# Moving the convolution's output product ahead of its gate in a two-layer transformer kernel

**Trace summary.** One profiled execution on the slowest core, in us unless ns is written; L12 is line 12 of the kernel. 1 busy time (PEld: TensorE's weight loads), 2 busy tenths in 40 slices (PEclk: granted clock), 3 DMA queues, 4 the chain that ended last, 5 costly groups with the idle time before them and its releaser, 6 DMA issues. The chain is left out here.

```text
span 2280.0 us, 27476 instructions
## 1 busy us (share of the span) xinstructions
PE 2207.2 (97%) x10008; PEld 1757.7 (77%) x10008; DVE 1023.3 (45%) x1645; ACT 676.4 (30%) x894; POOL 934.9 (41%) x712
## 2 busy tenths in 40 slices
PE   7999999999999999999999999996999988999999
PEld 5787777888888768877788888875867676888887
DVE  3577235555454646933446455475263334111111
ACT  4123443312213312244332212233255323212221
POOL 3454324444444444423344444442322212544444
PEclk9999999999999999999999999997999898999999
DMA  4222122333333332221133333331211102222322
GB/s 169 90 97 93 56 74 74 111 134 135 131 134 112 111 103 89 93 74 58 72 111 139 118 137 124 128 120 59 78 70 56 55 19 74 93 93 96 107 93 92
DMA packets 35235, 220.98 MB, mean 97 GB/s; under 512 B 5172, under 2 KB 5556, under 8 KB 9400
## 3 DMA queue, kind: packets, MB, share of 16 engines
q1 hardware_dynamic: 27696, 189.80, 23.8%
q10 hardware_dynamic: 7432, 29.74, 3.9%
HBM read 214.54 MB, written 2.10 MB: 95 GB/s over the span
## 5 line engine op out<-in xcount | busy, mean ns | idle before, releaser
L304 POOL TENSOR_TENSOR w_lo<-w_raw,w_hi 128x512 fp32r<-128x512 f32 x708 | 934.7, 1351 | 1331.9 <-ACT w_hi L728 1331.8
L321 PE MATMUL ps<-a_hi,w_hi 128*128 128x512 f32 (+1 forms) x1600 | 629.5, 393 | 2.1 <-POOL w_lo L304 2.1
L323 PE MATMUL ps<-a_hi,w_lo 128*128 128x512 f32 (+1 forms) x1600 | 623.2, 390 | 0.0
L322 PE MATMUL ps<-a_lo,w_hi 128*128 128x512 f32 (+1 forms) x1600 | 623.1, 389 | 0.0
L728 ACT ACTIVATE w_hi<-w_raw 128x2048 fp32r<-128x2048 f32 x177 | 339.1, 1916 | 880.8 <-PE ps L323 854.4
L321 PEld LDWEIGHTS ps<-a_hi,w_hi 128*128 128x128 f32 (+1 forms) x1600 | 297.1, 186 | 85.9 <-issue 20.7
L323 PEld LDWEIGHTS ps<-a_hi,w_lo 128*128 128x128 f32 (+1 forms) x1600 | 297.0, 186 | 67.1
L322 PEld LDWEIGHTS ps<-a_lo,w_hi 128*128 128x128 f32 (+1 forms) x1600 | 297.3, 186 | 63.7
L321 PE MATMUL ps<-b_hi,w_hi 128*128 128x512 f32 x816 | 326.3, 400 | 4.6 <-POOL w_lo L304 2.4
L322 PE MATMUL ps<-b_lo,w_hi 128*128 128x512 f32 x816 | 323.4, 396 | 0.0
L323 PE MATMUL ps<-b_hi,w_lo 128*128 128x512 f32 x816 | 323.3, 396 | 0.0
(11 more groups left out here) (236 smaller groups left out, 2230.7 us busy)
## 6 DMA issues: line engine op xcount, KB each, us to landing
w_raw<-in_weights SPq DMA_DIRECT2D x177, 1024.0 KB, 4.8
v<-in_ada ACTq DMA_DIRECT2D x24, 1024.0 KB, 4.8
x<-in_x_in SPq DMA_DIRECT2D x2, 1024.0 KB, 11.1
out<-x SPq DMA_DIRECT2D x8, 256.0 KB, 2.1
bias<-in_mult_bias ACTq DMA_DIRECT2D x1, 640.0 KB
cs_rope<-in_rope ACTq DMA_DIRECT2D x1, 512.0 KB, 8.2
g<-q ACTq DMA_DIRECT2D x16, 32.0 KB, 2.2
g<-k ACTq DMA_DIRECT2D x16, 32.0 KB, 2.0
```

The costliest lines, as they stand in the source:

```text
L304: last = nc.gpsimd.tensor_tensor(w_lo[:, s, piece], w_raw[:, s, piece], f32(w_hi[:, s, piece]), ALU.subtract)
L321: nc.tensor.matmul(o, wh, hi(kt), start=kt == 0, stop=False)
L322: nc.tensor.matmul(o, wh, lo(kt), start=False, stop=False)
L323: last = nc.tensor.matmul(o, wl, hi(kt), start=False, stop=kt == depth - 1)
```

**Timings so far.**

- time, median of 3 runs: 2281.97 us (2281.96 to 2285.09)
- profiled execution: its own time: 2281.97 us
- profiled execution: span of the core: 2280.0 us
- mean granted clock of TensorE in it: 0.985
- TensorE matmuls busy (share of the span): 2207.2 us (97%)
- VectorE busy: 1023.3 us (45%)
- ScalarE busy: 676.4 us (30%)
- GpSimd busy: 934.9 us (41%)

**Computes.**

```python
for l in range(2):
    u = rmsnorm(x, norm_mix[l])
    proj = u @ w_in[l]
    q, k, v, iq, ik, iw, cB, cC, ch, g = jnp.split(proj, offsets, axis=-1)
    ...
    y_attn = dsa_attention(q, k, v, iq, ik, iw) @ w_attn_out[l]               # top-k keys, 8 heads
    y_conv = (cB * short_conv(cC * ch, conv_w[l])) @ w_conv_out[l]            # 512 -> 1024
    gates = jax.nn.sigmoid(g.reshape(B, T, N_BRANCH, D))
    merged = gates[:, :, 0] * y_attn + gates[:, :, 1] * y_conv
    x = x + merged @ w_mix_out[l]
    u = rmsnorm(x, norm_mlp[l])
    x = x + jnp.square(jax.nn.relu(u @ w_mlp_up[l])) @ w_mlp_down[l]
```

**Change tried.** The blocks of YCONV move ahead of G1: its slots are now 28 to 31, and G1 takes 32 to 39. The first block of YCONV is now computed like that of YATT, with `tile_pair` over all four PSUM banks at once: it waits for the four banks, and then for `cy_split` at each of the four depth steps. ScalarE copies each tile of YCONV from PSUM to `yc`, and VectorE's `gated_conv` (from PSUM) becomes `gate_finish` (in SBUF), one a slot in slots 33 to 40, each ahead of the slot's read of the gate. The splits of the attention heads' output for YATT move from slots 40, 41, 42, 46 to 34, 38, 42, 46. The number and the shapes of the matmuls stay as they are.

```diff
--- before.py
+++ after.py
@@ -33,7 +33,7 @@
 
 BLK = 2048
 
-B_IQ, B_IK, B_Q, B_K, B_V, B_CONV, B_G1, B_YCONV, B_G0, B_YATT, B_MIX, B_MLP = 0, 1, 2, 4, 6, 8, 14, 18, 20, 24, 26, 30
+B_IQ, B_IK, B_Q, B_K, B_V, B_CONV, B_YCONV, B_G1, B_G0, B_YATT, B_MIX, B_MLP = 0, 1, 2, 4, 6, 8, 14, 16, 20, 24, 26, 30
 LAYER_BLOCKS = B_MLP + 8 * CHUNKS
 
 C_QA, C_KA, C_VA, C_IF, C_QM, C_KM, C_VM, C_OG, C_OUT, C_FF = 0, 2, 4, 6, 7, 9, 11, 13, 15, 19
@@ -59,8 +59,7 @@
 LOGIT_SLOT = 7
 TOPK_SLOT = [s for s in range(11, 30) if s not in (18, 19, 25)]
 HEAD_SLOT = 30
-GATE_SLOT = [*range(2 * B_G1, 2 * B_YCONV), *range(2 * B_G0, 2 * B_YATT)]
-Y_SLOT = [40, 41, 42, 46]
+Y_SLOT = [34, 38, 42, 46]
 
 
 K_ROT, K_ID, K_ONES, K_HALF, K_N = 0, 128, 256, 384, 512
@@ -171,6 +170,7 @@
         cy_split = sem("cy_split")
         gate_ready = sem("gate_ready")
         gate_tanh = sem("gate_tanh")
+        yc_ready = sem("yc_ready")
         scores_done = sem("scores_done")
         masked = sem("masked")
         exps_done = sem("exps_done")
@@ -453,18 +453,20 @@
                         for u in range(2):
                             token_tile(L, t + u, s, [(2 * u, 0), (2 * u + 1, 256)], 0, 256)
                             beside(L, t + u)
-                    elif B_YCONV <= j < B_G0 or B_YATT <= j < B_MIX:
-                        if j == B_YATT:
+                    elif B_YCONV <= j < B_G1 or B_YATT <= j < B_MIX:
+                        if j in (B_YCONV, B_YATT):
                             for u in range(4):
                                 pe.wait_ge(bank_free[(t + u) % 4], nth(L, LAYER_TILES // 4, (t + u) // 4))
+                            split = cy_split if j == B_YCONV else y_split
                             tile_pair([ps[(t + u) % 4][:, :] for u in range(4)], s, (y_hi, y_lo),
-                                      lambda kt: pe.wait_ge(y_split, nth(L, AT, kt)), depth=AT)
+                                      lambda kt: pe.wait_ge(split, nth(L, AT, kt)), depth=AT)
+                            if j == B_YCONV:
+                                beside(L, 2 * j)
+                                beside(L, 2 * j + 1)
                             continue
-                        if j == B_YCONV:
-                            pe.wait_ge(cy_split, nth(L, AT, AT - 1))
                         for u in range(4):
                             tile(L, t + u, s, AT, u * P, y_hi, y_lo)
-                            if u % 2 and j < B_G0:
+                            if u % 2 and j < B_G1:
                                 beside(L, 2 * j + u // 2)
                     else:
                         src = (b_hi, b_lo) if j >= B_MIX else (a_hi, a_lo)
@@ -809,7 +811,7 @@
                     last.then_inc(bank_free[b], 1)
                     if s == 2 * B_CONV - 1:
                         act.drain().then_inc(v_ready, 1)
-                if 2 * B_CONV <= s < 2 * B_G1 and (s - 2 * B_CONV) % 6 >= 4:
+                if 2 * B_CONV <= s < 2 * B_YCONV and (s - 2 * B_CONV) % 6 >= 4:
                     i = 2 * ((s - 2 * B_CONV) // 6) + s % 2
                     act.wait_ge(cy_ready, nth(L, AT, i))
                     nc.scalar.activation(y_hi[:, i, :], g[:, 6 + s % 2, :], ACT.Copy).then_inc(cy_hi, 1)
@@ -822,8 +824,8 @@
                     exps(L, h)
                 if s in Y_SLOT:
                     y_high(L, Y_SLOT.index(s))
-                if s in GATE_SLOT:
-                    i = GATE_SLOT.index(s)
+                if 2 * B_G1 <= s < 2 * B_YATT:
+                    i = s - 2 * B_G1
                     act.wait_ge(gate_ready, nth(L, 2 * KT, i))
                     nc.scalar.activation(g[:, i % 8, :], g[:, i % 8, :], ACT.Tanh, scale=0.5).then_inc(gate_tanh, 1)
 
@@ -834,9 +836,14 @@
                         act.wait_ge(tile_done, nth(L, LAYER_TILES, t))
                         if t == t1 - 1:
                             w_split(L, j + 2)
-                        if j < B_YCONV or B_G0 <= j < B_YATT:
+                        if j < B_YCONV or B_G1 <= j < B_YATT:
                             beside(L, 2 * j + t - t0, t)
-                        elif j < B_G0:
+                        elif j < B_G1:
+                            n = t - first_tile(B_YCONV)
+                            nc.scalar.activation(yc[:, n, :], ps[t % 4][:, :], ACT.Copy
+                                                 ).then_inc(bank_free[t % 4], 1)
+                            if n == KT - 1:
+                                act.drain().then_inc(yc_ready, 1)
                             if (t - t0) % 2:
                                 beside(L, 2 * j + (t - t0) // 2, t)
                         elif j < B_MIX:
@@ -1112,13 +1119,13 @@
                 dve.wait_ge(y_hi_ready, nth(L, AT, i))
                 tt(y_lo[:, i, :], q[:, i, :], f32(y_hi[:, i, :]), ALU.subtract).then_inc(y_split, 1)
 
-            def gated_conv(L, t):
-
-                i = t - first_tile(B_YCONV)
+            def gate_finish(L, i):
+
                 dve.wait_ge(gate_tanh, nth(L, 2 * KT, i))
-                dve.wait_ge(tile_done, nth(L, LAYER_TILES, t))
-                nc.vector.scalar_tensor_tensor(yc[:, i, :], g[:, i, :], 1.0, ps[t % 4][:, :], ALU.add, ALU.mult
-                                               ).then_inc(bank_free[t % 4], 1)
+                if i == 0:
+                    dve.wait_ge(yc_ready, nth(L, 1, 0))
+                nc.vector.scalar_tensor_tensor(yc[:, i, :], g[:, i, :], 1.0, yc[:, i, :], ALU.add, ALU.mult)
+                dve.drain()
 
             def convolve(L, s):
 
@@ -1184,7 +1191,7 @@
                         for i in range(1, TT):
                             nc.vector.memset(bias[0:64, TRI[i + 1] - 64:TRI[i + 1]], OUTSIDE)
                         dve.drain()
-                if 2 * B_CONV <= s < 2 * B_G1:
+                if 2 * B_CONV <= s < 2 * B_YCONV:
                     if s == 2 * B_CONV:
                         dve.wait_ge(lp_loaded, nth(L, 1, 0, 16))
                         for group, (r0, r1) in enumerate(ROPE_GROUPS):
@@ -1210,12 +1217,10 @@
                 h, part = divmod(s - HEAD_SLOT, 2)
                 if part == 0 and 0 <= h < HEADS:
                     mask_scores(L, h, HD ** -0.5)
-                if 2 * B_YCONV <= s < 2 * B_G0:
-                    gated_conv(L, t - 1)
-                    gated_conv(L, t)
-                    dve.drain()
-                if s in GATE_SLOT:
-                    i = GATE_SLOT.index(s)
+                if 2 * B_G1 <= s < 2 * B_YATT:
+                    i = s - 2 * B_G1
+                    if 0 < i <= KT:
+                        gate_finish(L, i - 1)
                     dve.wait_ge(tile_done, nth(L, LAYER_TILES, t))
                     tt(g[:, i % 8, :], ps[t % 4][:, :], rms[:, :], ALU.mult).then_inc(bank_free[t % 4], 1)
                     dve.drain().then_inc(gate_ready, 1)
@@ -1610,7 +1615,7 @@
         parts += [blocks(wiq), blocks(np.concatenate([wik, wik, wiw], axis=1)), blocks(wq), blocks(wk), blocks(wv)]
         for pair in range(2):
             parts += [blocks(m[:, 256 * pair:256 * pair + 256]) for m in (wc, wh, wb)]
-        parts += [blocks(wg1), blocks(a["w_conv_out"][l]), blocks(wg0), blocks(a["w_attn_out"][l]),
+        parts += [blocks(a["w_conv_out"][l]), blocks(wg1), blocks(wg0), blocks(a["w_attn_out"][l]),
                   blocks(a["w_mix_out"][l])]
         for c in range(CHUNKS):
             parts += [blocks(a["w_mlp_up"][l][:, 1024 * c:1024 * c + 1024]),
```

**Effect.** New time over old: 1.0074, so slower.

The changed kernel takes 2298.7 us (median of 5 runs, 2292.97 to 2299.01) against 2281.96 us before (5 runs): a ratio of 1.0074, interval 1.0062 to 1.0086, that is about 17 us slower. The profiled execution took 2293.53 us, its span is 2291.7 us.

The account below looks back on a forecast made before the run. The prediction took TensorE to bound the kernel where the change acts; next to no gain, 9.6 us of new waits over two layers and some tenths for softmax gave 2292 us, between 2286.5 and 2297 us.

Parts of the forecast that it names:

- No gain to be had: First layer's gates and output products, 195 to 345 us: TensorE waits only 1.0 us, so next to nothing to win.
- The wait, 4.8 us a layer: Start of the convolution's output product: TensorE stands about 4.8 us until VectorE has read the last tile's PSUM bank.
- The operands do not matter: Moved product's fourth depth step: low part ready at 195.6 us, other steps' matmuls run until 199.1, so no wait.
- The size, 9.6 us for the two waits: Start of the convolution's output product, both layers taken as alike: the new TensorE stops cost 9.6 us together.
- Some tenths for later softmax steps: Behind the new gate operation: softmax steps come later and add some tenths of a us.
- The way to end not slower: VectorE before the last tile's read: without slow operations, about 2 us wait each, 2286 us; within 0.2%: 9%.
- The prediction's saving of 2.6 us a layer: VectorE before the last tile's read: its lag falls by some 2.6 us a layer if its slow operations go.

**Why the direction was right and the size too small.**

**The main cause.** The change makes TensorE, which bounds the kernel, wait once more in each of two layers for VectorE. The moved product starts straight behind the convolution's last tile and wants the PSUM bank of that very tile; VectorE, which runs its convolution and top-k work first, has read it only some 5 us after it is done. TensorE stood for 4.98 us in each layer, and came back at half clock. With one top-k step of VectorE moved behind that read the wait fell to 2.02 us and the kernel took 2284.8 us, 1.0014 of the kernel before, where the changed kernel took 1.0074. So one top-k step makes about 3 of the 5 us; how the other 2 us divide among VectorE's work was not measured.

**No gain to be had: right.** The prediction said that there was nothing to win, since TensorE waited only 1.0 us in the first layer's gates and output products. The change shortened no wait there: in the changed kernel the same 1.0 us stands in the same place.

**The wait, 4.8 us a layer: right.** It was worked out from the time at which VectorE read that tile before the change (190.16 to 190.85 us) and the time at which TensorE finished it (186.1 us). The trace has 4.98 us. VectorE did its work in the same order with the same lag in the changed kernel.

**The operands do not matter: right.** The prediction had the last operand's low part ready in time for the fourth depth step. In the changed kernel's trace it is written by 196.88 us, and that step starts at 202.76. Computed tile by tile, without the wait for the bank, the same product waits for these operands instead, 7.2 us in the first layer. So the late VectorE is the cause and the bank only the first of its results that TensorE meets.

**The size, 9.6 us for the two waits: too small, and this is the step that failed.** The prediction priced the stop at its own length and took the matmuls behind it at 0.23 us each. They started 0.43 us apart at first, because the granted clock had gone from 1.00 to 0.50 while TensorE stood. A layer lost not 4.8 us but 7.34 and 7.82 us, 15.2 us together, in the stretch of the move, and the measured ratio means about 17 us in all. With TensorE kept busy by 20 extra matmuls through the same 5 us the clock stayed at 1.00, the layers lost 5.30 and 5.28 us, and the kernel took 2290.26 us, 1.005. So the clock's term, which the prediction had at nothing, is 4.6 us by the traces. With it the forecast of 2292 us becomes about 2296.6; the last 2 us up to the measured 2298.7 are not shown as a term of their own. The page "TensorE: Matmul & The Clock Gate" of the Trainium skill says in its section "What's actually happening" that "the default state is throttled, and activity releases the throttle"; by that rule a stop that brings the throttle back costs its own length and a slow stretch behind it, and this trace agrees, with a granted clock of 0.50 from 190 to 196 us around a stop that ended at 192.41.

**Some tenths for later softmax steps: not there.** Between the moved block and the end of the layer the changed kernel keeps its distance to the one before to within 0.1 us, so the gate operations ahead of the softmax cost TensorE nothing there.

**The way to end not slower: its condition did not come.** The prediction let the kernel end within 0.2% if VectorE ran without its slow operations in the new order, above all if the two tap additions (the convolution's accumulations over neighbouring tokens) took about 1.6 us instead of 3.32. They took 3.32 us again. Just before, the same pair for the other tile took 1.58 us. The prediction's saving of 2.6 us a layer was also more than this pair gives, 3.32 - 1.57 = 1.75 us; 2.6 comes out only with the multiplication ahead of the pair, which in the kernel before took 1.35 us in the slow case and 0.49 us in the quick one:

```profile
172.04 0.49 DVE L1136 TENSOR_SCALAR g<-g,lp 128x512 f32<-128x512 f32 x1
...
179.23 1.35 DVE L1136 TENSOR_SCALAR g<-g,lp 128x512 f32<-128x512 f32 x1
```

What differs beside the two pairs is GpSimd, which splits weights: it is idle beside the quick pair and busy beside the slow one, as its timeline in the changed kernel shows.

```profile
178.66 6.12 POOL L304 TENSOR_TENSOR w_lo<-w_raw,w_hi 128x512 fp32r<-128x512 f32 x4 [5.91 <-ACT w_hi L730]
```

The quick pair ran from 173.94 to 175.52, inside those 5.91 idle us, and the slow one from 182.00 to 185.32. In the traces of all five kernels (before, changed, and three variants of the changed one) the 20 such pairs that ran while GpSimd was idle took at most 1.58 us, and the 20 beside a working GpSimd at least 3.31. The page "SBUF — State Buffer" of the Trainium skill, section "SBUF: two separate sides", says that a VectorE operation with two SBUF inputs and a GpSimd operation that reads SBUF exclude each other on a shared port pair; the 1.58 and 3.32 us agree with it. No run took GpSimd's work away there, so that it is the cause is not shown by experiment, and how much of the 5 us of lag it makes was not measured.

**What stays open.** The medians differ by 17 us and the two stretches by 15.2 us in the trace. The difference lies within the interval of the ratio (14 to 20 us). Over 15 executions of the changed kernel and 14 further ones of the kernel before the medians are 2298.4 and 2282.8 us, 15.6 us apart. Code that the change doesn't touch moves by as much as these 2 us between the two profiled executions: behind the same wait of 2.65 us at the start of the second layer TensorE went on at a granted clock of 0.50 in the kernel before and of 1.00 in the changed one, which was 2.6 us in the changed kernel's favour and luck, not the change.

**What to carry to other kernels.**

When a block of work is moved to stand directly behind the work that produces its inputs and holds its buffers, look up when the reading engine is really through with them, not when the producing engine is: an engine that is 45% busy over the kernel was 4 us behind in this stage, and what had hidden that was the gate that the move took from between the two. Price a new stop of TensorE at its length plus the slow matmuls behind it: 5.0 us of wait cost 7.3 to 7.8 us here.

**What the runs showed of the hardware.**

The granted clock fell to half during stops of 4.98 us in both layers, and the matmuls behind them were back at full pace about 4.4 us after they had gone on in the first layer and 5.3 us in the second. With one top-k step moved behind the read, both stops were 2.02 us. The clock stayed at 1.00 in the first layer, and in the second it fell after TensorE had already gone on: six matmuls were issued at full pace, and then, from 951.16 us, came about eight at 0.43 us. A wait of 2.65 us at the start of the second layer, in code that the change leaves alone, was followed by 0.50 in the trace of the kernel before and by 1.00 in that of the changed kernel. So a short wait cost 2.3 us at one place and 3.9 us at another, with the same code and the same 2.02 us of waiting, and its length alone did not tell which.
